# Softmax attention: the order of two steps on ScalarE, Exp of the new scores and copy of turned probabilities

### What is the reference?

```python
def block(args):                       # differential attention
    s = jnp.einsum('bhmqd,bhmkd->bhmqk', qi, k).astype(jnp.float32) * scale
    p = _masked_softmax(s, t[:, None] >= pos[None, :])
    a = p[:, :, 0] - lam * p[:, :, 1]
    return jnp.einsum('bhqk,bhkd->bhqd', a.astype(v.dtype), v)
...
s = jnp.einsum('bgjtd,bgcd->bgjtc', q, k_cmp).astype(jnp.float32) * scale
p_cmp = _masked_softmax(s, cmp_end[None, :] <= pos[:, None])   # compressed branch
o_cmp = jnp.einsum('bgjtc,bgcd->bgjtd', p_cmp.astype(q.dtype), v_cmp)
...
p = _masked_softmax(sc, mask)                                  # selected, window
return jnp.einsum('bgjqk,bgkd->bgjqd', p.astype(vb.dtype), vb)
...
o = g[..., 0:1] * o_cmp + g[..., 1:2] * o_slc + g[..., 2:3] * o_win
```

### Which lines change?

In each round g of ScalarE's list the copy of turned probabilities of group g-2 (`take_turned`) goes from the first place to behind the Exps of group g, and in round u = 4 of an NSA tile behind the Exp of the compressed branch too. The instructions, buffers and waits are the same.

```diff
                 for g in range(G + 2):
                     t, u = g // U - DA_TILES, g % U
                     nsa = 0 <= t < NSA_TILES
-                    if g >= 2:
-                        take_turned(g - 2)
                     if g < G:
                         exps(g)
                     if nsa and u == 4:
                         act.wait_ge(M["a_cm"], t + 1)
                         nc.scalar.activation(csv, csv, ACT.Exp).then_inc(M["a_ce"], 1)
+                    if g >= 2:
+                        take_turned(g - 2)
                     if u == 4 and 1 - DA_TILES <= t <= 0:
```

### What does the profiler show before the change?

One profiled execution on the slowest core, in us unless ns is written; L12 is line 12 of the kernel. 1 busy time (PEld: TensorE's weight loads), 2 busy tenths in 40 slices (PEclk: granted clock), 3 DMA queues, 4 the chain that ended last, 5 costly groups with the idle time before them and its releaser, 6 DMA issues. The chain is left out here.

```text
span 3885.2 us, 41685 instructions
## 1 busy us (share of the span) xinstructions
PE 3486.6 (90%) x13886; PEld 2361.7 (61%) x13886; DVE 2174.4 (56%) x4271; ACT 1216.5 (31%) x2225; POOL 1606.3 (41%) x960
## 2 busy tenths in 40 slices
PE   6999999899999999999999999897778778777777
PEld 4888676688878887766788876663333333333332
DVE  6546257433326455466333265478677777667664
ACT  3332226443323323145333233432222222222221
POOL 3446330244545455210444632335444444444442
PEclk9999999999999999999999999998998998999998
DMA  6526320122435454200223421269999999999996
GB/s 243 194 95 259 110 98 1 45 97 97 166 126 184 146 201 179 98 17 16 88 97 112 179 82 49 93 255 408 421 422 421 421 421 422 421 421 421 420 420 275
DMA packets 141434, 839.57 MB, mean 216 GB/s; under 512 B 15824, under 2 KB 16464, under 8 KB 63952
## 3 DMA queue, kind: packets, MB, share of 16 engines
q0 software_dynamic: 73728, 536.90, 33.5%
q1 hardware_dynamic: 67536, 300.56, 21.5%
HBM read 835.31 MB, written 2.10 MB: 216 GB/s over the span
## 5 line engine op out<-in xcount | busy, mean ns | idle before, releaser
L256 POOL TENSOR_TENSOR wlo<-wraw,whi 128x1024 fp32r<-128x1024 f32 x357 | 906.2, 2543 | 1462.9 <-ACT whi L252 1462.6
L252 ACT ACTIVATE whi<-wraw 128x1024 fp32r<-128x1024 f32 x357 | 377.4, 1058 | 663.4 <-DMA wraw<-in_wts 371.8
L263 PE MATMUL f_ps<-f_hh,whi 128*128 128x512 f32 x1408 | 550.3, 391 | 0.9 <-DVE f_hl L352 0.9
L264 PE MATMUL f_ps<-f_hl,whi 128*128 128x512 f32 x1408 | 548.2, 389 | 0.0
L265 PE MATMUL f_ps<-f_hh,wlo 128*128 128x512 f32 x1408 | 548.1, 389 | 0.0
L1967 PE MATMUL g_psF<-g_low,g_diagb 128*128 128x512 f32 x660 | 327.6, 650 | 101.0 <-ACT g_diagb L2025 100.9
L1967 PE MATMUL g_psF<-g_own,g_diagb 128*128 128x512 f32 x576 | 279.8, 636 | 71.9 <-ACT g_diagb L2025 71.9
L521 DVE TENSOR_TENSOR f_a<-f_sg,f_ps 128x512 f32<-128x512 f32 x88 | 60.5, 688 | 503.6 <-PE f_ps L265 487.1
L1967 PE MATMUL g_psF<-g_top,g_diagb 128*128 128x512 f32 x524 | 261.8, 651 | 72.3 <-ACT g_diagb L2025 72.2
L1967 PEld LDWEIGHTS g_psF<-g_low,g_diagb 128*128 128x128 f32 x660 | 134.7, 208 | 288.9 <-issue 288.9
L2019 ACT ACTIVATE g_dotb<-g_dotb 128x4 f32<-128x4 f32 (+1 forms) x134 | 27.5, 205 | 898.4 <-DVE g_dotb L2109 898.4
(11 more groups left out here) (400 smaller groups left out, 6396.9 us busy)
## 6 DMA issues: line engine op xcount, KB each, us to landing
wraw<-in_wts SPq DMA_DIRECT2D x360, 512.0 KB, 3.3
m_wrow<-in_ada SPq DMA_DIRECT2D x52, 1024.0 KB, 6.8
m_erow<-in_ada SPq DMA_DIRECT2D x28, 1024.0 KB, 5.0
p_wt<-in_wtok SPq DMA_DIRECT2D x2, 3168.0 KB, 10.5
p_wt<-in_w SPq DMA_DIRECT2D x2, 3072.0 KB, 9.7
g_low<-in_uv,idx POOLq DMA_INDIRECT x165, 24.8
g_own<-in_uv,idx POOLq DMA_INDIRECT x144, 24.3
g_top<-in_uv,idx POOLq DMA_INDIRECT x131, 24.8
```

Of the source, the lines that this page charges most:

```text
L252: self.nc.scalar.activation(self.T.whi[:, j % 4], self.T.wraw[:, j % 2], ACT.Copy).then_inc(self.M["w_hi"], 1)
L256: self.nc.gpsimd.tensor_tensor(self.T.wlo[:, j % 4], self.T.wraw[:, j % 2], self.T.whi[:, j % 4].bitcast(F32), ALU.subtract).then_inc(self ...
L263: self.nc.tensor.matmul(out, hi, xh, start=first, stop=False)
L264: self.nc.tensor.matmul(out, hi, xl, start=False, stop=False)
```

### What were the times without the change?

| what | before |
|---|---|
| median of three runs | 3890.43 us (3886.95 to 3890.82) |
| the profiled execution | 3886.95 us, span 3885.2 us |
| busy share of the span: PE, DVE, ACT, POOL | 90%, 56%, 31%, 41% |
| first layer's attention, 583 to 720 us from the start: PE, DVE, ACT busy | 125.78, 101.71, 86.82 us of 137.00 |
| second layer's, 1698 to 1822 us: PE, DVE, ACT busy | 113.92, 96.66, 82.73 us of 124.00 |
| granted TensorE clock in these two stretches | 0.98 and 0.99 of full speed |

### What was predicted before the run?

The prediction took TensorE, nearly always busy in order, to bound the attention stage, with slack on ScalarE. It summed +10 us for copies behind the small Exp and -1 us for earlier Exps to +9 us: 3899.5 us, range 3890 to 3908.

### Faster or slower?

Change in run time: +0.57%.

The changed kernel took 3912.98 us (median of four runs, 3908.22 to 3913.55) against 3890.57 us for the kernel before: 22.4 us more, a ratio of 1.0057 with a 95% interval of 1.004 to 1.0075. The direction was forecast, the size was not: 9 us were expected, and the time lies above the range of 3890 to 3908 us.

What follows compares the result with a forecast made beforehand.

Steps and rivals of the forecast that it cites:

- copies behind the small Exp of the compressed branch: Fifth group of each NSA tile: the copy inherits that Exp's wait for VectorE; 8 x 1.25 = 10 us over two layers.
- copies behind other late Exps: Elsewhere in the tiles: at most 0.3 us a tile, mostly hidden in existing waits for VectorE, not counted in the sum.
- earlier Exps: Attention stage: Exps ahead of copies shorten almost nothing on the path; 1 us gained over both layers.
- 1.9 us of stall: NSA tile: transposes reusing the copy's PSUM buffers, and the scores behind them, start some 1.9 us late.
- 1.25 us a tile: NSA tiles: net delay after a 0.92 us wait absorbs part and the next copy is late; 1.1 to 1.3 us.
- The rival: NSA tiles: TensorE's VectorE waits absorb 0.9 of every 1.25 us, earlier Exps pay the rest; 3890 us, same: chance 0.36.

### Why the kernel became slower, and why more than forecast

**The main cause.** On ScalarE the copies of turned (transposed) probabilities out of PSUM moved behind Exps that wait for VectorE, and TensorE, the engine that bounds this stage, can't transpose on until a copy frees its PSUM buffer. In the NSA tiles of the first layer its transposes now stand 14.3 us in nine waits for ScalarE's copies, where they stood 6.0 us, for VectorE's scaling. Part of the time behind such stalls ran at the lower of TensorE's two clocks. The loss is 22.4 us, and 24.5 us when measured again.

**Where the forecast of 9 us went wrong.** It was a sum of three terms: 10 us for copies behind the small Exp of the compressed branch, nothing for copies behind other late Exps, and 1 us gained by earlier Exps. Taking the parts off one after the other, the runs showed in their places 11.2 us for the first (9.1 us if counted from the 22.4 us), 5.5 us for copies behind a reload of ScalarE's Exp table, 7.8 us for what is left of the swap, and no gain. By construction these make up the 24.5 us. So the large term held in total, and the step that failed is the one that put the other late Exps at nothing. TensorE's lower clock, which the sum left out too, is spread over these parts.

**The largest part is the small Exp of the compressed branch, as forecast.** The prediction said that in the fifth round of each NSA tile the copy inherits the wait of that Exp for VectorE. With the copy put ahead of this Exp alone, and the swap kept everywhere else, the loss fell from 24.5 us (22.4 us in the first measurement) to 13.3 us. With the old order everywhere but there, the loss was 16.0 us. With the small Exp a round later in three of the four tiles, where VectorE had answered, the loss was 14.2 us though the copy still stood behind it. These three tiles lost 0.3 us each more than with the copy ahead of the small Exp, so the inherited wait costs, and the 0.41 us of work little. The parts don't simply add up (11.2 us taken away, 16.0 us alone), since one stall shifts what the next one finds, and since the clock does not fall in the same tiles.

**The stall was sized well, its price in the tile only on average.** Forecast were 1.9 us of stall, and 1.79 us came. The prediction let TensorE's next wait for VectorE, 0.92 us, absorb part, and had the next transposes late again, for 1.25 us a tile. In the changed kernel those transposes waited for nothing: the 0.92 us were absorbed whole. In the second and third NSA tile, at full clock, the small Exp adds 0.9 us each, less than forecast. Alone in the old order it costs 0.66 and 0.92 us in the two tiles whose clock was not lower than before, and 1.97 to 2.17 us in the six with a lower clock. That the term came out near 10 us is therefore partly luck: its price was too high at full clock, and the lower clock, which it left out, made up for it.

**The first failed step: the round of the table load was missed.** The prediction treated the four NSA tiles as alike. In the first one ScalarE takes a square root and must load the table of Exp again, 1.28 us, ahead of the next Exp. Before, a copy stood between the square root and the load and was done in time. After, the copy comes behind the wait for the maxima, the load and two Exps, and the transposes stand 2.28 us for it instead of 0.42 us for VectorE. With the old order in this one round of each layer the kernel took 5.5 us less (3895.00 against 3900.45 us). The Trainium skill, "ScalarE: Activation LUTs", section "What ACT_TABLE_LOAD costs", gives 1283 ns for the load, which this trace shows, and about 1380 ns of drain beside it for a switch of the set. The trace doesn't show the drain: the load begins at 646.76 us and the Exp at 648.06, 0.02 us after its end.

**The second failed step: "mostly hidden in existing waits for VectorE".** The prediction gave copies behind late Exps (Exps that wait for their maxima) at most 0.3 us a tile and put them at nothing in its sum. With the small Exp and the table load both out of the way, the last three tiles still lose 0.61, 1.11 and 0.59 us in each layer. With 0.22 us of one first tile that is 4.8 us, and the timed loss is 7.8 us (3.1 to 10.5 by its interval). TensorE's waits for VectorE do not hide this lateness of the copy, because both come from the same late VectorE: the scaled probabilities came at 0.92 and 0.72 us of waiting, the copy behind the late Exps at 1.11 and 1.02 us. Of the 7.8 us some 3 us lie outside the changed stage and stay unexplained.

**The third failed step: the clock was left out.** A stall was priced as its own length. In the last tile of the changed kernel, measured again, TensorE stood 1.99 us, and then its granted clock fell from 1.00 to 0.50 (2.4 to 1.2 GHz): 24 matmuls of the values took 2.48 us instead of 1.53. With idle matmuls in the earlier stall of that tile the wait of 1.99 us was still there, but the clock stayed at 1.00, and the tile lost 1.49 us instead of 3.02. In the first NSA tile the clock stood at 0.50 from 638 to 645 us; its mean over the tile was 0.84, where the kernel before had 0.93. The Trainium skill, "TensorE: Matmul & The Clock Gate", section "What's actually happening", says that an engine that has been idle runs at 1.2 GHz and a busy one at 2.4; the rows agree in the levels.

What the clock costs in all can be estimated from busy TensorE time, since the matmuls are the same. In the eight NSA tiles it grew by 13.0 us in the first profile of the changed kernel, where they lost 26.8 us, and by 7.4 us in the second, where they lost 21.1. With the small Exp and the table load out of the way, where no tile had a lower clock than before, it grew by 1.2 us. That leaves an estimate of 6 to 12 us for the lower clock, contained in the parts above. The experiment with idle matmuls does not sharpen it: its total (22.5 us lost) can't be told from that of the changed kernel (22.4 and 24.5 us).

**The rival fell, though one half of its reading came true.** In it, waits for VectorE were to absorb 0.9 us of each 1.25 us and earlier Exps to pay for the rest. The 0.92 us were absorbed, but of a stall of 1.79 us. And no tile of any profile became shorter than before by more than 0.01 us, so the 1 us that the prediction credited to earlier Exps didn't come either. TensorE had waited 0.7 us in all in the first layer for buffers that an Exp frees, so there was almost nothing to win.

### What carries over to other kernels?

When two steps on an in-order engine change places, list for each round what the step put first waits for: the moved step inherits that wait, whatever it needs itself, and the engine with slack becomes the one that others wait for. Go through the rounds that are not like the others (a branch joined in, a square root that costs a table load on the way back), since there the inherited wait is longest. And do not let an existing wait pay for a new one before checking that both don't come from the same late engine.

### What did the runs show of the hardware that was not expected?

TensorE's granted clock can fall behind short stalls even in tiles in which it is over 80% busy (18.15 of 22.60 us in the last tile): after a wait of 1.99 us in the last tile it fell to 0.50 in two profiles of the changed kernel, and not where an earlier wait of that tile had been partly filled with matmuls that nobody reads, though the wait of 1.99 us remained. The price shows where the same tile ran both ways: with the old order everywhere but at the small Exp, the third NSA tile took 23.67 us at a mean clock of 0.93 in the first layer and 22.60 us at 1.00 in the second. Where it falls differs from execution to execution and from layer to layer: the second NSA tile took 24.13 us in the first layer and 25.19 us in the second of the same execution, with the clock at 1.00 throughout in the first and at 0.63 from 1784 to 1788 us in the second.
